# Experts of a mixture layer: tokens gathered two experts at a time from split copies, outputs scattered two at a time, gate and up columns in units of 512

## The chip, the cores and the metric

One Trainium2 chip, one core. The metric is the device time of one execution of the whole program in microseconds (us). The kernel before was run three times.

## What is computed

Two transformer blocks on 256 tokens of width 1024, all float32, each of depth 2. The change touches one stage only, the feed-forward part of layer 1 of the first block, a mixture of eight experts:

```python
def swiglu(x, wg, wu, wd):
    return (jax.nn.silu(x @ wg) * (x @ wu)) @ wd

logits = h @ router                        # 256 x 8
top_logits, top_idx = lax.top_k(logits, 2)
gates = softmax(top_logits)
# for every expert e: the tokens that chose it, in order
ys = swiglu(xs_e, wg[e], wu[e], wd[e])     # 1024 -> 2816 -> 1024
out[token] += gate * ys
h = layer_norm(ALPHA * h + out)
```

Each expert has 3 x 1024 x 2816 float32 weights, 34.6 MB; the eight together are 277 of the 504 MB that the program reads.

## The kernel before, in words

**Weights.** All weights pass through one stream of 1 MB loads (`Stream`, `sync_weights`, line 330): five buffers `raw`, filled by SyncE's queue as they come free. Each load is two pieces of 128 x 1024. ScalarE casts a piece to float32r (`w_high`, line 344), VectorE subtracts to get the rest (`w_low`, line 355); there are four pairs (`PAIRS`). TensorE forms each product from three float32r matmuls, high x high, high x low and low x high (`three`, lines 375 to 377); a piece of the experts takes 6 of them, 512 columns wide: two feature tiles x 3 for gate and up, two halves x 3 for down. ScalarE may cast a piece once TensorE is done with the piece four earlier, so the pipeline is paced by whichever engine is slowest.

**Routing** (`tensor_route`, `scalar_route`, `vector_route`). TensorE transposes `h`, forms the logits, and turns them back; VectorE selects the two largest by token (`sel`), TensorE counts ranks, VectorE gives each token its place among the expert's tokens (`base`). Spin matmuls (line 440) fill TensorE's waits.

**Gather** (`tensor_gather`, line 1183). For each expert VectorE makes a selection matrix `pick` (tokens x 128 slots, line 1147) and the same times the gate, `pickg` (line 1153). TensorE multiplies `h`, tile by tile, with `pick`, all in fp32: 8 feature tiles x 2 token tiles of 128 columns, into banks 6 and 7. An fp32 matmul stands in the trace as two records. ScalarE copies each bank to `moe_xs_high` (line 1203), VectorE subtracts to `moe_xs_low` (line 1160). TensorE then transposes `pickg` (line 1191) and ScalarE copies it to `pickT` (line 1208).

**The expert** (`tensor_expert`). 2816 columns in 11 units of 256. A unit is 4 pieces; each holds 256 gate and 256 up columns of two feature tiles, so a product is 512 wide and gate and up share a bank. ScalarE takes silu of the gate half (line 1322), VectorE multiplies (line 1350), and after the next unit TensorE transposes the 256 hidden columns in two fp32 transposes (line 1268); ScalarE and VectorE split them into `hidT` high and low (lines 1309, 1339). Then 22 down pieces accumulate in banks 4 and 5; ScalarE copies one half of `y` (line 1328), VectorE the other (line 1357).

**Scatter** (`tensor_scatter`, line 1225). Four fp32 matmuls of 512 columns, `pickT` x `y`, one for each token tile and half, alternating in banks 6 and 7; VectorE adds each to `total` (line 1240).

**Order.** The three engines run generators of side work (`Sides`), advanced one step after every second piece. During expert e the scatter of e-1 comes first, then the gather of e+1. The gather of expert 0 stands ahead of the first expert, the scatter of expert 7 behind the last. In expert 1 VectorE also makes a small table for experts with more than 128 tokens (`vector_over`); such experts would be run again in a conditional part (`overflow`).

Of the kernel before, what the change touches and what calls it, by code (L numbers as in the profile page):

```python
# [15 lines left out]
P = 128  # L16
# [42 lines left out]
LAYER_COLS = (2, 3, 0, 1, 4, 5) + tuple(range(8, 20)) + (6, 7) + tuple(range(20, 34))  # L59

# [116 lines left out]
def expert_loads(wg, wu, wd):  # L177
    g, u = (w.rearrange("(k p) n -> p k n", p=P) for w in (wg, wu))
    loads = []
# [37 lines left out]
class Stream:  # L217
# [3 lines left out]
    def __init__(self, k, name, take, loads, raw, pairs):  # L221
        self.loads, self.pieces = loads, 2 * len(loads)
        self.raw = [take(f"raw{i}", CHUNK) for i in range(raw)]
        self.high = [take(f"w_high{i}", PIECE, dt=F32R) for i in range(pairs)]
        self.low = [take(f"w_low{i}", PIECE, dt=F32R) for i in range(pairs)]
        self.landed = [k.sem(f"{name}landed{i}") for i in range(raw)]
# [16 lines left out]
class Chip:  # L243


    def __init__(self, nc, A, const_at, ctx):
# [20 lines left out]
        self.weights = Stream(self, "", self.sb, all_loads(A), RAW, PAIRS)  # L267
# [190 lines left out]
def scalar_transposes(k):  # L458
    q = k.nc.scalar
    base = 4 * k.transposed  # L460
    for b in range(4):
        t, g = divmod(b, 2)
# [512 lines left out]
class MoeArea:  # L975
    def __init__(self, take):
# [6 lines left out]
        self.pick, self.pickg = take("pick", TT * P, TT), take("pickg", TT * P, TT)  # L983
        self.pickT = [take(f"pickT{i}", TT * P, TT) for i in range(2)]
        self.xs = [[take(f"xs_{n}{i}", KT * SLOTS, KT, dt=F32R) for n in ("high", "low")] for i in range(2)]
        self.y = [take(f"y{i}", D) for i in range(2)]
        self.hidT = [take(n, FT * SLOTS, FT, dt=F32R) for n in ("hidT_high", "hidT_low")]
        self.gate_s, self.hid_s = [take(f"gate_s{i}", 256) for i in range(2)], [take(f"hid_s{i}", 256) for i in range(2)]
        self.total = take("total", TT * D, TT)

# [29 lines left out]
def scalar_route(k, m):  # L1020
    A_ = k.nc.scalar
    scalar_transposes(k)
# [55 lines left out]
def vector_gates(k, m):  # L1078
# [3 lines left out]
    def in_turn(inst):  # L1082
# [8 lines left out]
    in_turn(V.tensor_tensor(r["gate"][:, :, 0:E], r["share"], mx[:, 6:8].unsqueeze(2).to_broadcast((P, TT, E)),  # L1091
                            ALU.mult))
# [39 lines left out]

class Turn:


    def __init__(self, m, st, n, column, block, over):
        self.st, self.n, self.column, self.block, self.over = st, n, column, block, over
        self.xs, self.y, self.pickT = m.xs[n % 2], m.y[n % 2], m.pickT[n % 2]
        self.base = N_EXPERT * (n - E) if over else AT_MOE + N_EXPERT * n


def vector_gather(k, m, u):
    V, n = k.nc.vector, u.n
    if n:
        V.wait_ge(k.sem("pickT_turned"), n)
    for t in range(TT):
        V.tensor_scalar(m.pick[:, t, :], k.rank, m.base[:, u.block, t, u.column], m.r["sel"][:, t, u.column],
                        ALU.is_equal, ALU.mult).then_inc(k.sem("picked"), 1)
    if n == 0:
        vector_gates(k, m)  # L1150
    V.wait_ge(k.sem("picked"), 2 * n + 2)
    for t in range(TT):
        V.tensor_scalar(m.pickg[:, t, :], m.pick[:, t, :], m.r["gate"][:, t, u.column], None, ALU.mult).then_inc(
            k.sem("weighed"), 1)
    yield
    for g in range(2):
        yield
        V.wait_ge(k.sem("xs_high"), 2 * n + g + 1)
        at = (slice(None), slice(4 * g, 4 * g + 4))
        V.tensor_tensor(u.xs[1][at], k.banks[6 + g].rearrange("p (k s) -> p k s", k=4), u.xs[0][at].bitcast(F32),  # L1160
                        ALU.subtract).then_inc(k.sem("xs_low"), 1)
        yield
    yield
    yield


def tensor_gather(k, m, u):
    T, n = k.nc.tensor, u.n
    yield
    T.wait_ge(k.sem("picked"), 2 * n + 2)  # L1170
    for g in range(2):
        if u.over:
            T.wait_ge(k.sem("added"), 4 * n)
        elif n >= 2:
            T.wait_ge(k.sem("added"), 4 * (n - 2) + 3 + g)
        elif n == 1 and g == 0:
            T.wait_ge(k.sem("pickT_made"), 1)
        elif n == 1:
            T.wait_ge(k.sem("xs_low"), 2)
        for i in range(4):  # L1180
            for t in range(TT):
                kk = 4 * g + i
                mm = T.matmul(k.banks[6 + g][:, i * P:(i + 1) * P], k.h[:, t, kk * P:(kk + 1) * P], m.pick[:, t, :],  # L1183
                              start=(t == 0), stop=(t == TT - 1))
        mm.then_inc(k.sem("xs_gathered"), 1)
        yield
        yield
    T.wait_ge(k.sem("weighed"), 2 * n + 2)
    T.wait_ge(k.sem("xs_low"), 2 * n + 1)
    for t in range(TT):  # L1190
        mm = T.transpose(k.banks[6][:, t * P:(t + 1) * P], m.pickg[:, t, :], k.shared_const("ident"))
    mm.then_inc(k.sem("pickT_turned"), 1)
    yield
    yield


def scalar_gather(k, m, u):
    A_, n = k.nc.scalar, u.n
    yield
    for g in range(2):  # L1200
        yield
        A_.wait_ge(k.sem("xs_gathered"), 2 * n + g + 1)
        A_.copy(u.xs[0][:, 4 * g:4 * g + 4, :], k.banks[6 + g].rearrange("p (k s) -> p k s", k=4)).then_inc(
            k.sem("xs_high"), 1)
        yield
    yield
    A_.wait_ge(k.sem("pickT_turned"), n + 1)
    A_.copy(u.pickT, tile2(k.banks[6][:, 0:2 * P])).then_inc(k.sem("pickT_made"), 1)
    yield


def tensor_scatter(k, m, u):
    T, n = k.nc.tensor, u.n
    T.wait_ge(k.sem("y_made_act"), n + 1)
    T.wait_ge(k.sem("y_made_dve"), n + 1)
    for i in range(4):
        t, half = divmod(i, 2)
        if i == 0:
            ahead = n + 1 < E
            T.wait_ge(k.sem("pickT_made"), n + 2 if ahead else n + 1)  # L1220
        elif i == 1:
            T.wait_ge(k.sem("xs_low"), 2 * (n + 2 if ahead else n + 1))
        else:
            T.wait_ge(k.sem("added"), 4 * n + i - 1)
        T.matmul(k.banks[6 + half], u.pickT[:, t, :], u.y[:, half * 512:(half + 1) * 512], start=True,  # L1225
                 stop=True).then_inc(k.sem("scattered"), 1)
        yield
    yield


def vector_scatter(k, m, u):
    V, n = k.nc.vector, u.n
# [1125 lines left out]
```

## Time and profile before

| | us |
|---|---|
| median of 3 runs | 2194.89 |
| range of the runs | 2194.32 to 2195.77 |
| the profiled execution, its time | 2194.44 |
| the profiled execution, its span (first to last instruction) | 2193.1 |
| busy in the span: TensorE | 2157.5 |
| VectorE | 1557.6 |
| ScalarE | 1321.9 |
| GpSimd | 37.4 |
| stage of the experts, first product to last | 430.2 to 1223.0 |

The profile is one execution. TensorE's matmuls are pipelined: a record of 512 columns lasts 0.39 us while the next starts 0.23 after it, so the cost of a matmul is read from the starts of neighbours, not from its duration. PE is TensorE, PEld its weight load, DVE VectorE, ACT ScalarE, POOL GpSimd, SP SyncE. In waits, "A <- B" is A idle until B.

### The profile page before, as it was taken

Reading aid. Unit: us, or ns where it says so; the run is one execution under the profiler, and the core shown is the slowest. Engines: PE = TensorE matmul, PEld = TensorE weight load, DVE = VectorE, ACT = ScalarE, POOL = GpSimd, SP = SyncE. Lnnn points to the kernel's source line nnn. Section 1 sums busy time; section 2 is a strip of 40 time slices with the busy share of each in tenths; the row PEclk is TensorE's granted clock in tenths of the full one; section 3 lists DMA queues with packets and bytes.
Section 4 is the critical chain, followed back from the end, with each engine's and each line's share of the span. In section 5 each row is a group of like instructions: output and inputs, shape, how many; then the busy total and the mean of one; then the engine's idle time right before and its main releaser. Section 6 shows DMA issues by size and latency. Waiting matters only on the chain.

```text
span 2193.1 us, 32402 instructions
## 1 busy us (share of the span) xinstructions
PE 2157.5 (98%) x13432; PEld 1924.3 (88%) x13432; DVE 1557.6 (71%) x1852; ACT 1321.9 (60%) x1594; POOL 37.4 (2%) x42
## 2 busy tenths in 40 slices
PE   7999999999999999999999899999999999999998
PEld 6899989787888888887878799998998999998986
DVE  5565565699989898989999776566554576666554
ACT  4544436477777787777778474574553654755543
POOL 0000000000000000000000000000110000000100
PEclk9999999999999999999999999999999999999999
DMA  8355554399999999999999555644655555544652
GB/s 280 130 195 184 190 169 139 131 341 353 343 347 355 325 372 319 367 334 367 334 354 373 183 181 166 192 135 135 201 194 192 173 185 162 178 135 154 191 193 77
DMA packets 386073, 511.49 MB, mean 233 GB/s; under 512 B 13056, under 2 KB 343936, under 8 KB 385920
## 3 DMA queue, kind: packets, MB, share of 16 engines
q1 hardware_dynamic: 380944, 498.64, 68.6%
q10 hardware_dynamic: 4976, 10.70, 1.5%
q8 instruction: 109, 1.79, 0.3%
q14 instruction: 44, 0.36, 0.0%
HBM read 503.53 MB, written 1.05 MB: 230 GB/s over the span
## 4 chain that ended last, share of the span: by engine, by line
PE 95%; DVE 3%; issue 1%; DMA 0%; ACT 0%; DVEq 0%; ACTq 0%
PE bank L375 28%; PE bank L377 28%; PE bank L376 28%; PE bank L1183 1%; PE bank L1616 1%; PE bank L1225 1%; PE bank L402 1%; PE bank L1268 1%; PE bank L440 1%; PE bank L408 1%; DVE h L538 1%; DVE h L534 1%; DVE stats L527 1%; PE bank L1879 0%; PE bank L1855 0%
## 5 line engine op out<-in xcount | busy, mean ns | idle before, releaser
L355 DVE TENSOR_TENSOR w_low<-raw,w_high 128x1024 fp32r<-128x1024 f32 x938 | 1127.9, 1223 | 428.7 <-ACT w_high L344 416.8
L344 ACT CAST w_high<-raw 128x1024 fp32r<-128x1024 f32 x938 | 970.4, 1050 | 451.9 <-PE bank L377 429.4
L375 PE MATMUL bank<-x_high,w_high 128*128 128x256 f32 x1712 | 484.5, 283 | 0.0
L376 PE MATMUL bank<-x_low,w_high 128*128 128x256 f32 x1712 | 481.0, 281 | 0.0
L377 PE MATMUL bank<-x_high,w_low 128*128 128x256 f32 x1712 | 480.9, 281 | 0.0
L375 PEld LDWEIGHTS bank<-x_high,w_high 128*128 128x128 f32 x1712 | 322.6, 188 | 0.4
L376 PEld LDWEIGHTS bank<-x_low,w_high 128*128 128x128 f32 x1712 | 322.7, 188 | 0.2
L377 PEld LDWEIGHTS bank<-x_high,w_low 128*128 128x128 f32 x1712 | 322.6, 188 | 0.0
L375 PE MATMUL bank<-w_high,moe_xs_high 128*128 128x512 f32 x704 | 291.0, 413 | 1.3 <-DVE moe_xs_low L1160 1.3
L377 PE MATMUL bank<-w_high,moe_xs_low 128*128 128x512 f32 x704 | 275.6, 392 | 0.0
L376 PE MATMUL bank<-w_low,moe_xs_high 128*128 128x512 f32 x704 | 274.9, 390 | 0.0
L375 PEld LDWEIGHTS bank<-w_high,moe_xs_high 128*128 128x128 f32 x704 | 132.3, 188 | 30.6 <-issue 4.8
L376 PEld LDWEIGHTS bank<-w_low,moe_xs_high 128*128 128x128 f32 x704 | 132.6, 188 | 29.3 <-issue 5.0
L377 PEld LDWEIGHTS bank<-w_high,moe_xs_low 128*128 128x128 f32 x704 | 132.1, 188 | 28.4
L375 PE MATMUL bank<-w_high,moe_hidT_high 128*128 128x512 f32 x352 | 138.3, 393 | 0.0
L377 PE MATMUL bank<-w_high,moe_hidT_low 128*128 128x512 f32 x352 | 137.1, 389 | 0.0
L376 PE MATMUL bank<-w_low,moe_hidT_high 128*128 128x512 f32 x352 | 137.1, 389 | 0.0
L375 PE MATMUL bank<-w_high,x_high 128*128 128x256 f32 (+1 forms) x448 | 134.4, 300 | 0.0
L376 PE MATMUL bank<-w_low,x_high 128*128 128x256 f32 (+1 forms) x448 | 132.4, 296 | 0.0
L377 PE MATMUL bank<-w_high,x_low 128*128 128x256 f32 (+1 forms) x448 | 132.4, 295 | 0.0
L375 PE MATMUL bank<-w_high,mlp_hid_high 128*128 128x512 f32 x256 | 99.8, 390 | 0.0
L376 PE MATMUL bank<-w_low,mlp_hid_high 128*128 128x512 f32 x256 | 99.6, 389 | 0.0
(316 smaller groups left out, 2792.1 us busy)
## 6 DMA issues: line engine op xcount, KB each, us to landing
raw<-in_moe_wg SPq DMA_DIRECT2D x176, 512.0 KB, 5.2
raw<-in_moe_wu SPq DMA_DIRECT2D x176, 512.0 KB, 6.7
raw<-in_moe_wd SPq DMA_DIRECT2D x88, 1024.0 KB, 6.8
raw<-in_w_in SPq DMA_DIRECT2D x84, 1024.0 KB, 5.7
raw<-in_w_up SPq DMA_DIRECT2D x32, 1024.0 KB, 5.4
raw<-in_w_down SPq DMA_DIRECT2D x32, 1024.0 KB, 4.9
raw<-in_w_out SPq DMA_DIRECT2D x16, 1024.0 KB, 4.9
raw<-in_ffn_wg SPq DMA_DIRECT2D x11, 1024.0 KB, 5.2
```

The costliest lines, as they stand in the source:

```text
L344: q.copy(high, raw).then_inc(st.cast, 1)
L355: q.tensor_tensor(low, raw, high.bitcast(F32), ALU.subtract).then_inc(st.low_made, 1)
L375: T.matmul(out, stationary[0], moving[0], start=start, stop=False, skip_group_check=True)
L376: T.matmul(out, stationary[0], moving[1], start=False, stop=False, skip_group_check=True)
L377: return T.matmul(out, stationary[1], moving[0], start=False, stop=stop, skip_group_check=True)
L402: T.matmul(out[:, j, :], w[:, kk, j * P:(j + 1) * P], k.x[0][:, i, :], start=(i == 0 and j == 0 and w is piece[0]), stop=False, skip_group ...
L408: mm = T.matmul(out[:, j, :], piece[0][:, kk, j * P:(j + 1) * P], k.x[1][:, i, :], start=False, stop=(i == KT - 1), skip_group_check=True)
L440: k.nc.tensor.matmul(k.banks[bank][:, 0:2 * P], k.shared[:, 0:P], k.shared[:, 0:2 * P], start=True, stop=True)
L527: V.bn_stats(st[:, i, :], src[:, i * 512:(i + 1) * 512]).then_inc(own.sem, 1)
L534: V.scalar_tensor_tensor(out=h[:, t, :], in0=src, scalar=mv[:, 0:1], in1=gains[:, 0, :], op0=ALU.subtract, op1=ALU.mult).then_inc(own.sem, 1)
L538: V.scalar_tensor_tensor(out=h[:, t, :], in0=h[:, t, :], scalar=rstd, in1=gains[:, 1, :], op0=ALU.mult, op1=ALU.add).then_inc(k.sem("norme ...
L1183: mm = T.matmul(k.banks[6 + g][:, i * P:(i + 1) * P], k.h[:, t, kk * P:(kk + 1) * P], m.pick[:, t, :], start=(t == 0), stop=(t == TT - 1))
```

## The change

- **Tokens split once.** In the routing ScalarE casts `h` to float32r (`h_high`, two copies of 128 x 1024, one behind each token tile's transposed copies), GpSimd subtracts to `h_low` (two instructions).
- **Gather by pairs** (0,1), (2,3), (4,5), (6,7). `pick` is float32r and holds both experts, 256 columns. Eight fills a pair: two feature tiles of `h_high`, then the same of `h_low`, each 2 x 2 matmuls of 256 columns. The high fill gives the high part of the gathered tokens and the low fill the low part, so ScalarE copies both (two copies of 256 columns a fill, one for each expert) and VectorE subtracts nothing. The first gather uses four banks, the others two (6 and 7); they run in experts 1, 3 and 5, one fill a step, from the second step on. An expert's first four pieces wait for the fills that they read. The gathered tokens lie in `k.x` and one more place.
- **Gates.** `pickg` is gone. After a pair's gather TensorE transposes `pick` as it is and forms the gates by slot, with a one-column fp32 matmul for each token tile; ScalarE copies both. `y` is scaled by the gate when ScalarE (high) and VectorE (low) read it, both halves on both engines, as float32r.
- **Scatter by pairs**, in experts 2, 4 and 6, expert 6 alone in expert 7, expert 7 behind the last. A quarter of a pair is four float32r matmuls of 512 (two experts, high and low). The last one runs its high parts first, over four banks.
- **Units of 512** (five, and one of 256). A gate piece is 512 gate columns of two feature tiles, then come the up pieces; a load is one transfer with rows of 2 KB in HBM where it was two with rows of 1 KB. ScalarE takes silu at the fifth piece of the unit, VectorE multiplies at the first of the next, four transposes follow at its fifth, into the gate's bank.
- The stream's buffers for the conditional part are no longer allocated there.

The core of the diff:

```diff
 def expert_loads(wg, wu, wd):
...
-    for j in range(FT // 2):
-        cols = slice(j * 256, (j + 1) * 256)
-        for ks in (slice(0, 4), slice(4, 8)):
-            loads.append(Load(4, (ALL, slice(0, 256), g[:, ks, cols]), (ALL, slice(256, 512), u[:, ks, cols])))
+    for at, width in UNITS:
+        if width == 512:
+            loads += [Load(4, (ALL, ALL, w[:, ks, at:at + 512])) for w in (g, u) for ks in halves]
...
 def scalar_route(k, m):
-    scalar_transposes(k)
+    for t in range(TT):
+        scalar_transposes(k, (t,))
+        A_.copy(m.split[0][:, t, :], k.h[:, t, :]).then_inc(k.sem("h_high"), 1)
...
 def gpsimd_route(k, m):
+    for t in range(TT):
+        k.nc.gpsimd.wait_ge(k.sem("h_high"), t + 1)
+        k.nc.gpsimd.tensor_tensor(m.split[1][:, t, :], k.h[:, t, :], m.split[0][:, t, :].bitcast(F32),
+                                  ALU.subtract).then_inc(k.sem("h_low"), 1)
...
+def tensor_gather(k, m, group, scatters, banks):
+    T.wait_ge(k.sem("picked"), TT * (last + 1))
...
+    for fill in range(FILLS):
+        pair, w = divmod(fill, 2)
+        bank = k.banks[banks[fill % len(banks)]]
+        if fill >= len(banks):
+            T.wait_ge(k.sem("xs_made"), group[0].xs_made(fill - len(banks)))
+        for j in range(2):
+            kk = 2 * pair + j
+            for t in range(TT):
+                mm = T.matmul(bank[:, j * width:(j + 1) * width], m.split[w][:, t, kk * P:(kk + 1) * P],
+                              m.pick[:, t, 0:width], start=(t == 0), stop=(t == TT - 1))
...
+def scalar_gather(k, m, group, g, banks):
...
+        for i, u in enumerate(group):
+            A_.copy(u.xs[w][:, 2 * pair:2 * pair + 2, :], bank[:, :, i, :]).then_inc(k.sem("xs_made"), 1)
...
+def tensor_pickT(k, m, group):
+    T.wait_ge(k.sem("gates"), 1)
+    T.wait_ge(k.sem("xs_made"), group[0].xs_made(FILLS - 1))
+    for i, u in enumerate(group):
...
+        for t in range(TT):
+            T.transpose(bank[:, t * P:(t + 1) * P], pick[:, t, :], k.shared_const("ident"))
...
+        for t in range(TT):
+            gate = m.over_gate[:, t:t + 1] if u.over else m.r["gate"][:, t, u.column]
+            mm = T.matmul(bank[:, S:S + 1], pick[:, t, :], gate, start=(t == 0), stop=(t == TT - 1))
...
+def tensor_scatter(k, m, group, gathered):
...
+        parts = [(u, w) for u in group for w in range(2)]
+        for n, (u, w) in enumerate(parts):
+            mm = T.matmul(k.banks[banks[i]], u.pickT[:, t, :], u.y[w][:, half * 512:(half + 1) * 512], start=(n == 0),
+                          stop=(n == len(parts) - 1))
...
 def tensor_expert(k, m, u, sides):
...
+    for j, (_, width) in enumerate(UNITS):
+        for part in range(width // 64):
+            if part == 4:
+                if j:
+                    turn(j - 1)
             piece = tensor_piece(k, st)
-            if j == 0 and part == 0:
-                T.wait_ge(k.sem("xs_low"), 2 * n + 2)
+            if j == 0 and part < 4:
+                T.wait_ge(k.sem("xs_made"), u.xs_made(2 * part + 1))
             if j >= 2 and part == 0:
-                T.wait_ge(k.sem("expert_gated"), 11 * n + j - 1)
+                T.wait_ge(k.sem("hidT_low"), hidden(n, j - 2))
+            out = k.banks[2 * (j % 2) + part // 4]
...
 def scalar_expert(k, m, u, sides):
...
+            scalar_casts(k, st, at + ahead)
+            if part == 4:
+                gate(j, at)
+                if j:
+                    turn(j - 1)
...
+    for half in range(2):
+        A_.activation(u.y[0][:, half * 512:(half + 1) * 512], k.banks[4 + half], ACT.Copy, scale=u.slot_gate).then_inc(
+            k.sem("expert_y_high"), 1)
...
 def vector_expert(k, m, u, sides):
...
+            vector_lows(k, st, at + ahead)
+            if part == 0 and j:
+                gated(j - 1, at)
+            if part == 4 and j:
+                turn(j - 1)
```

## Rows read from the trace of the kernel before

**Rows 1.** The page, the chain that ended last, by engine.
```profile
PE 95%; DVE 3%; issue 1%; DMA 0%; ACT 0%; DVEq 0%; ACTq 0%
```
**Rows 2.** Busy time by stretch; last columns: granted clock, DMA share, GB/s.
```profile
430.00:1223.00 793.00, 792.74 (x3638) 646.60 (x3638) 725.62 (x808) 606.90 (x732) 0.00 (x0) 1.00 1.03 347
493.00:515.00 22.00, 22.00 (x101) 18.15 (x100) 20.54 (x20) 17.40 (x20) 0.00 (x0) 1.00 1.01 382
517.00:537.00 20.00, 20.00 (x85) 15.70 (x84) 18.06 (x22) 14.55 (x17) 0.00 (x0) 1.00 1.10 349
```
**Rows 3.** Waits, 430 to 1228 us: us in total, times, longest.
```profile
ACT w_high L344 <- PE bank L377: 142.9, 324, 2.4
...
PEld bank L375 <- DVE w_low L355: 1.7, 7, 0.2
```
**Rows 4.** TensorE's timeline, a group of hidden transposes: start, us, instruction.
```profile
546.59 0.39 PE L377 MATMUL bank<-w_high,moe_xs_low 128*128 128x512 f32 x1
546.83 0.38 PE L1268 MATMUL bank<-shared,moe_hid_s 128*128 128x128 f32 x2
...
547.28 0.39 PE L376 MATMUL bank<-w_low,moe_xs_high 128*128 128x512 f32 x1
```
**Rows 5.** The same, half a gather.
```profile
557.25 0.40 PE L377 MATMUL bank<-w_high,moe_xs_low 128*128 128x512 f32 x1
557.49 1.95 PE L1183 MATMUL bank<-moe_pick,h 128*128 128x128 f32 x16
...
559.50 0.40 PE L376 MATMUL bank<-w_low,moe_xs_high 128*128 128x512 f32 x1
```
**Rows 6.** The same, a quarter of a scatter.
```profile
529.16 0.39 PE L377 MATMUL bank<-w_high,moe_xs_low 128*128 128x512 f32 x1
529.39 1.02 PE L1225 MATMUL bank<-moe_y,moe_pickT 128*128 128x512 f32 x2
...
530.48 0.40 PE L376 MATMUL bank<-w_low,moe_xs_high 128*128 128x512 f32 x1
```
**Rows 7.** The same, float32r matmuls of 256 columns in a later stage.
```profile
1559.91 0.28 PE L375 MATMUL bank<-x_high,w_high 128*128 128x256 f32 x1
1560.03 0.28 PE L376 MATMUL bank<-x_low,w_high 128*128 128x256 f32 x1
```
**Rows 8.** The same, fp32 matmuls of 8 columns in the routing.
```profile
422.96 0.37 PE L1014 MATMUL bank<-moe_sel,shared 128*128 128x8 f32 x2
423.18 0.37 PE L1015 MATMUL bank<-moe_sel,shared 128*128 128x8 f32 x2
```
**Rows 9.** The same, the first gather and the first product.
```profile
425.01 3.73 PE L1183 MATMUL bank<-moe_pick,h 128*128 128x128 f32 x32
...
430.23 0.47 PE L375 MATMUL bank<-w_high,moe_xs_high 128*128 128x512 f32 x1 [1.27 <-DVE moe_xs_low L1160]
```
**Rows 10.** Groups of instructions, 430 to 1223 us: busy us, mean ns, idle before.
```profile
L355 DVE TENSOR_TENSOR w_low<-raw,w_high 128x1024 fp32r<-128x1024 f32 x529 | 632.1, 1223 | 65.7 <-ACT w_high L344 54.4
L344 ACT CAST w_high<-raw 128x1024 fp32r<-128x1024 f32 x527 | 545.6, 1054 | 144.0 <-PE bank L377 142.9
...
L1203 ACT CAST moe_xs_high<-bank 128x512 fp32r<-128x512 f32 x14 | 8.1, 578 | 0.0
...
L1147 DVE TENSOR_SCALAR moe_pick<-first_const,moe_base,moe_sel 128x128 f32<-128x128 f32 x14 | 4.2, 345 | 0.0
```
**Rows 11.** VectorE's timeline in the routing; GpSimd's one large group of the program.
```profile
413.71 1.28 DVE L538 SCALAR_TENSOR_TENSOR h<-h,stats,gains 128x1024 f32<-128x1024 f32 x1
...
L2203 POOL TENSOR_TENSOR mlp_relu<-mlp_relu 128x512 f32<-128x512 f32 x32 | 33.3, 1040 | 724.2 <-ACT mlp_relu L2169 724.2
```
**Rows 12.** The timeline behind the last expert.
```profile
1222.58 0.39 PE L377 MATMUL bank<-w_high,moe_hidT_low 128*128 128x512 f32 x1
...
1223.93 0.68 DVE L1357 COPY moe_y<-bank 128x512 f32<-128x512 f32 x1
...
1228.61 0.69 DVE L1240 TENSOR_TENSOR moe_total<-moe_total,bank 128x512 f32<-128x512 f32 x1 [0.17 <-PE bank L1225]
```

More of the change, by code:

```diff
@@ L217, with __init__ @@
 class Stream:
-    def __init__(self, k, name, take, loads, raw, pairs):
+    def __init__(self, k, name, loads, raw, high, low):
         self.loads, self.pieces = loads, 2 * len(loads)
[L223 to L226, printed above, removed]
+        self.raw, self.high, self.low = raw, high, low
+        self.landed = [k.sem(f"{name}landed{i}") for i in range(len(raw))]
         self.cast, self.used = k.sem(name + "cast"), k.sem(name + "used")
@@ L1167, in tensor_gather @@
[L1167 to L1171, printed above, removed]
-        if u.over:
[L1173 to L1180, printed above, removed]
-            for t in range(TT):
-                kk = 4 * g + i
-                mm = T.matmul(k.banks[6 + g][:, i * P:(i + 1) * P], k.h[:, t, kk * P:(kk + 1) * P], m.pick[:, t, :],
-                              start=(t == 0), stop=(t == TT - 1))
+        self.first, self.company = (n, 1) if over else (n - n % 2, 2)
@@ L1246, in no_scatter, with unit_tiles, unit_bank @@
         yield
-def in_order(*work):
-    for g in work:
-        yield from g
-LAST_TURN = 2
+QUARTERS = [(*divmod(i, 2), bank) for i, bank in enumerate(SCATTER_BANKS)]
+LAST_QUARTERS = [(t, half, LAST_SCATTER_BANKS[2 * t + half]) for half in range(2) for t in range(TT)]
+LAST_TURNS = {1: len(UNITS) - 2, 4: len(UNITS) - 1}
+LAST_COPIES = {2: len(UNITS) - 2, 5: len(UNITS) - 1}
+def unit_tiles(j):
+    at, width = UNITS[j]
+    return at // P, width // P
+def unit_bank(k, j):
+    return k.banks[2 * (j % 2)]
@@ L1323, in scalar_expert, with gate @@
[L1323 to L1328 removed]
+    last = len(UNITS) - 1
+    def gate(j, used):
+        A_.wait_ge(st.used, used)
+        if j >= 2:
+            A_.wait_ge(k.sem("hid_turned"), hidden(n, j - 2))
+        A_.activation(m.hid_s[j % 2][:, 0:UNITS[j][1]], unit_bank(k, j)[:, 0:UNITS[j][1]], ACT.Silu).then_inc(
+            k.sem("expert_gate"), 1)
@@ new lines, in scalar_expert @@
+    for i in range(FT):
+        scalar_casts(k, st, at + i + ahead)
+        if i == 0:
+            gate(last, at)
+        if i in LAST_COPIES:
+            turn(LAST_COPIES[i])
+    A_.wait_ge(k.sem("slot_gated"), n + 1)
+    if n >= 2:
+        A_.wait_ge(k.sem("scattered"), 4 * scatter_of(n - 2) + 4)
+    A_.wait_ge(st.used, u.base + N_EXPERT)
+    for half in range(2):
+        A_.activation(u.y[0][:, half * 512:(half + 1) * 512], k.banks[4 + half], ACT.Copy, scale=u.slot_gate).then_inc(
+            k.sem("expert_y_high"), 1)
@@ new lines, in vector_expert @@
+    for i in range(FT):
+        vector_lows(k, st, at + i + ahead)
+        if i == 0:
+            gated(last, at)
+        if i in LAST_COPIES:
+            turn(LAST_COPIES[i])
+    for half in range(2):
+        cols = slice(half * 512, (half + 1) * 512)
+        V.wait_ge(k.sem("expert_y_high"), 2 * n + half + 1)
+        V.scalar_tensor_tensor(out=u.y[1][:, cols], in0=k.banks[4 + half], scalar=u.slot_gate,
+                               in1=u.y[0][:, cols].bitcast(F32), op0=ALU.mult, op1=ALU.subtract).then_inc(
+            k.sem("expert_y_low"), 1)
```

383 lines of the change are left out of this document (205 added, 178 removed).

## The prediction

> **What bounds the kernel now.** I read four views in this order. First the chain that ended last: TensorE holds 95% of it [rows 1], so work taken off any other engine brings nothing by itself. Then the busy time by stretch. The experts run from 430 to 1223 us; there TensorE is busy 792.7 of 793 us, VectorE 726 and ScalarE 607, the granted clock is full, and the DMA share stands at 1.03 with 347 GB/s [rows 2]. So TensorE sets the pace, and three other resources follow close behind. Third, the waits: ScalarE waited 142.9 us for TensorE to free a weight pair, while TensorE's weight load waited 1.7 us in all for the low parts of the weights [rows 3]. The weight pipeline is driven by TensorE; a TensorE instruction removed here shortens the stage, until one of the others takes over.
>
> Fourth, the timeline, for what TensorE does besides the products with weights. Each expert has 22x2x2x3 + 22x2x3 = 396 products 512 columns wide, one every 0.227 us. 8x396x0.2275 = 721 us; the other 72 us of the stage are four kinds of side work, read as the time between two products less the two regular steps of 0.454:
> - a group of two hidden transposes: 547.28 - 546.59 - 0.454 = 0.236 us [rows 4], 88 groups, 20.8 us;
> - half a gather, 8 fp32 matmuls that stand as 16 records: 559.50 - 557.25 - 0.454 = 1.80 us [rows 5], 14 in the stage, 25.2 us (the first expert's gather lies ahead of it);
> - a quarter of a scatter, one fp32 matmul in two records: 530.48 - 529.16 - 0.454 = 0.87 us [rows 6], 28 in the stage, 24.2 us;
> - two transposes of the gated selection, as a hidden group: 7 x 0.236 = 1.7 us.
> Together 71.9 us.
>
> **The change, part by part, on TensorE.**
> Gather. A pair of experts takes 8 fills of 4 matmuls, float32r and 256 columns wide: 32 matmuls. Such a matmul with weights steps at 1560.03 - 1559.91 = 0.12, over many 0.118 us [rows 7]: 3.8 us a pair, three pairs in the stage, 11.3. Gain 13.9.
> Scatter. Three pairs with 4 quarters of 4 float32r matmuls of 512, and expert 6 alone with 4x2: (48+8) x 0.227 = 12.7. Gain 11.5.
> Hidden transposes. The number of transposes stays; there are 40 groups of four and 8 of two. One more transpose costs what one fp32 record steps, 0.11 us (0.22 for two, [rows 8]): 40 x (0.236+0.22) + 8 x 0.236 = 20.1. Gain 0.7.
> Selection. Four groups in the stage (the first is now inside it), each 4 transposes (0.44), 4 fp32 matmuls of one column that give the gates by slot, and 0.13 for the change of kind. No matmul of one column is in the trace; the nearest, 8 columns wide, takes 0.22 [rows 8]. It can hardly cost more, and could cost next to nothing (0.03) if columns alone counted; I take 0.22, since rows 8 are already nearly without columns. 4 x (0.44+0.88+0.13) = 5.8 against 1.7. Loss 4.1 (0.9 at the other end).
> Sum on TensorE: 13.9 + 11.5 + 0.7 - 4.1 = 22.0 us.
>
> **Start of the stage.** Now TensorE gathers from 425.01 and the first product starts at 430.23, after ScalarE's copy and VectorE's subtraction in turn [rows 9]. After: two more selections on VectorE (2x0.345, [rows 10]) delay the start by 0.7; 32 matmuls take 3.8; with four banks the last fills wait for 8 copies of 256 columns. A copy of 512 takes 0.578 [rows 10]; 256 lie between 0.29 and 0.58, I take 0.35, as most of a short copy is fixed. The last fill then ends near 429.7: gain 0.5 (between -1.3 and 0.7). The split of the tokens: the two ScalarE copies of 1024 columns (1.05 each, as the casts of rows 10) fall where ScalarE waits and push only its loads of the gains, which nobody needs before the end of the stage, 1 us back; the two subtractions on GpSimd, whose queue holds nothing else there, at 1.04 for 512 columns some 2.1 each [rows 11], end 4 us ahead of the gather. The first of them overlaps the last normalising instruction of VectorE at 413.71 [rows 11] by some 0.9 us. No row shows the two engines together, so this costs 0 to 0.9; I take 0.3, since the overlap is part of one instruction. By the Trainium skill (GPSIMD Engine Reference, § Specifications) GpSimd shares its SBUF interfaces with VectorE and contends with instructions that have two SBUF inputs, which this one has; by that the term would be nearer 0.9 than 0.
>
> **End of the stage.** Now TensorE ends at 1222.97, VectorE's half of y starts at 1223.93 and the last addition at 1228.61, 6.3 us later [rows 12]. After, ScalarE makes both high halves (2x0.58, [rows 10]), VectorE the low halves behind its last low part (from 1224.0, 2x0.69), the last four additions follow without a wait between them (4x0.69): 1228.2 against 1229.3. Gain 1.1 (0 to 1.5).
>
> **New waits.** (a) The selections of a pair are made at the second piece of experts 1, 3 and 5, and the gather asks for them two pieces later, 4 x 1.36 = 5.4 us after the expert began. VectorE has before that 0.2 on the way, 0.58 for ScalarE's half and 2x0.69 for y, two low parts (2x1.22) and 4x0.345: about 6.0 us, less the overlap of neighbouring instructions. I take 0.5 a time (0 to 1.0). (b) The transposes of the selection stand at the tenth step, one step behind the last fill, and ask for its copies: cast 1.05, two copies 0.7 and 0.2 on the way, against a piece of 1.36. 0.6 a time (0.2 to 1.5). Three times both: 3.3 us. Behind these waits TensorE's next piece is queued, nothing else; ScalarE and VectorE use the time.
> (c) At the fifth piece of a unit ScalarE has a cast, a silu and a hidden copy, both now 512 wide: 1.05+0.58+0.58. Its next cast ends about 3.1 us after the piece began, the low part 4.4 us after, and TensorE wants it at 5.4. It is covered by 1.0 us; cost 0. (d) VectorE is busy 726/8 = 90.7 us an expert now. Two token subtractions and two additions of 512 columns go (4x0.69), one low half of y comes (0.69): 88.6 of 96.8 us, the same share as now, no new bound.
> (e) DMA. SyncE issues one transfer of 1 MB instead of two of 512 KB for 20 of 22 loads. Gate and up rows are 1 KB in HBM now, 2 KB after, in those 20; down rows are 4 KB. Where 1 KB loads are behind, they come at 349 GB/s with a share of 1.10; the down loads keep 382 at 1.01 [rows 2]. TensorE wants 1.049 MB each 2.83 us = 371 GB/s between side work. 2 KB rows lie between 349 and 382 GB/s or above; I take 370, so the five buffers cover it, cost 0 (0 to 5). Here the trace contradicts a rule: the Trainium skill (DMA: Bandwidth & Descriptors, § Where 436 GB/s comes from) has HBM bind near 358 GB/s for a core; the 276.8 MB of the experts would take 773 us by it, about the length that I forecast, so it would leave the sum nearly where it is, but the 382 above is over it.
>
> **Sum.** 22.0 + 0.5 - 0.3 + 1.1 - 3.3 = 20.0 us. The profiled execution took 2194.44 us, span 2193.1. After: span 2173.1, time 2174.4. It stands 0.45 under the median and inside the three runs, so **2174.5 us**.
>
> **Rivals.**
> 1. *DMA becomes the bound*: if 2 KB rows bring no more than 349 GB/s, 22 loads take 66.1 us and 11 down loads 29.9, 96.0 an expert; that is under my mean of 96.8, but experts without gather (0 and the even ones) run short by 1 to 2 us each, so up to 5 us: 2179. For: the share of 1.10. Against: the down loads. 8%.
> 2. *Late beats*: VectorE is close to full, and the waits (a), (b) are 2 us or more and drag a few pieces behind them, or units wait 0.1 to 0.2 each: 6 to 12 us back, 2183. For: the cover of 1.0 us in (c). Against: only 1.7 us of such waits now [rows 3]. 14%.
> 3. *The gather doesn't get its rate*: if float32r matmuls with the split tokens step at 0.22 like fp32 of 256 columns, 96 x 0.1 = 9.8 us stay: 2184. Against: rows 7, same type and width. 3%.
> 4. *Slower than before*: the fifth piece of the 48 units. If the wide silu, hidden copy and subtraction bring the low part not 1.0 us early but later than 0.42 us after TensorE wants it, 48 x 0.42 = 20 us are gone; at 0.6 late it is 2203. It needs 1.6 us more on a path of 4.4, against rows 10. 4%.
> Forecast 71%, between 2171 (no waits) and 2178.
>
> The range: below, no waits and a free gate matmul, 2174.5 - 3.3 - 3.2 = 2168; above, through rivals 1 to 3, 2185. Left out are rival 4 and the far ends. A change under 0.2% (4 us) can't be told from none here. Faster 0.94, same 0.02, slower 0.04.
>
> **What would show it.** Right: expert period 96.3 to 97.3 us against 99.1; gather steps of 0.12, scatter quarters of 0.23 a matmul; idle time of TensorE under 5 us in the stage, ahead of the gather and the selection transposes; first product near 429.7; VectorE's tail as above. Wrong: TensorE waiting for low parts at every unit (rival 4), SyncE's loads landing after ScalarE wants them (rival 1), the stage's TensorE work not near 771 us.

## The result and the profile after

The changed kernel takes **2190.16 us** (median of 18 runs, 2189.84 to 2191.45), the kernel before 2194.65 us (18 runs, 2194.14 to 2195.77). The ratio is 0.998, 95% interval 0.9972 to 0.9987: faster by 4.5 us, where 20 were forecast and the range ended at 2185. The direction held, the size did not. The profiled execution has a span of 2189.1 us.

The page's chain of after, by engine: TensorE still holds it, as in [rows 1].
```profile
PE 94%; DVE 4%; issue 1%; ACT 1%; DMA 0%; DVEq 0%; ACTq 0%
```
Busy time by stretch, columns as in [rows 2]. TensorE is busy 788 of 790 us here too, VectorE and ScalarE have slack, and the DMA share fell from 1.03 to 0.98. So none of the other resources took over.
```profile
430.00:1220.00 790.00, 788.13 (x3542) 637.59 (x3542) 710.15 (x689) 616.09 (x706) 0.00 (x0) 1.00 0.98 349
```
The waits of 400 to 1240 us. ScalarE still waits for TensorE to free a weight pair, longer than before [rows 3]. TensorE's own waits are the two forecast ones: the gather for its selection (L1220) and the selection's transposes (L1247).
```profile
ACT w_high L349 <- PE bank L382: 167.6, 417, 1.3
...
PEld bank L1247 <- issue: 2.5, 3, 0.8
PEld bank L1220 <- DVE moe_pick L1191: 2.4, 4, 0.6
```
From the first to the last product start, the stage took 430.23 to 1222.58 before, 792.3 us. After it takes 429.60 to 1220.20, 790.6 us; forecast were 774. Gather and scatter did get cheaper, as TensorE's timeline of after shows, one stretch below the other (start, us, instruction):
```profile
425.68 0.73 PE L1220 MATMUL bank<-moe_pick,moe_h_high 128*128 128x256 f32 x4
...
429.12 0.64 PE L1220 MATMUL bank<-moe_pick,moe_h_low 128*128 128x256 f32 x4
429.60 0.39 PE L380 MATMUL bank<-w_high,x_high 128*128 128x512 f32 x1
...
434.97 0.40 PE L382 MATMUL bank<-w_high,x_high 128*128 128x512 f32 x1
435.20 0.38 PE L1247 MATMUL bank<-shared,moe_pick 128*128 128x128 f32 x2
435.42 0.50 PE L1252 MATMUL bank<-moe_gate,moe_pick 128*128 128x1 f32 x4
435.79 0.42 PE L1247 MATMUL bank<-shared,moe_pick 128*128 128x128 f32 x2
...
610.75 0.40 PE L381 MATMUL bank<-w_low,moe_hidT_high 128*128 128x512 f32 x1
...
612.85 0.39 PE L381 MATMUL bank<-w_low,moe_hidT_high 128*128 128x512 f32 x1
...
629.41 0.40 PE L1278 MATMUL bank<-moe_y_high,moe_pickT 128*128 128x512 f32 x1
...
630.34 0.39 PE L380 MATMUL bank<-w_high,moe_xs 128*128 128x512 f32 x1
```
A fill of the gather takes 0.48 us for four matmuls, a quarter of a scatter 630.34 - 629.41 = 0.93 us for four (the other three are left out, as are rows wherever dots stand). Now the part that I did not look at again: 610.75 and 612.85 are nine products apart, so one takes 2.10/9 = **0.2333 us**. The kernel before, at the same place, eleven rows of which these are the first and the last:
```profile
610.70 0.39 PE L376 MATMUL bank<-w_low,moe_hidT_high 128*128 128x512 f32 x1
...
612.97 0.39 PE L377 MATMUL bank<-w_high,moe_hidT_low 128*128 128x512 f32 x1
```
Ten steps in 2.27 us, 0.227 each. The same instruction, type and shape, with the clock full in both, costs 6.6 ns more (0.2333 - 0.2267, the latter from several steps in a row), and there are 8x396 = 3168 of them. The groups say it too, in the mean duration of one. Of the kernel after (first the experts' hidden values, then their tokens in the first tile of `k.x`, where 64 of the 328 belong to another stage, then their tokens in the tile of their own; the fourth group is the MLP's, which the change doesn't touch):
```profile
L381 PE MATMUL bank<-w_low,moe_hidT_high 128*128 128x512 f32 x352 | 139.2, 395 | 0.0
...
L381 PE MATMUL bank<-w_low,x_high 128*128 128x512 f32 x328 | 129.5, 395 | 0.0
...
L381 PE MATMUL bank<-w_low,moe_xs 128*128 128x512 f32 x176 | 69.6, 395 | 0.0
...
L381 PE MATMUL bank<-w_low,mlp_hid_high 128*128 128x512 f32 x256 | 99.6, 389 | 0.0
```
Of the kernel before, where both values stood already:
```profile
L376 PE MATMUL bank<-w_low,moe_hidT_high 128*128 128x512 f32 x352 | 137.1, 389 | 0.0
...
L376 PE MATMUL bank<-w_low,ffn_hid_high 128*128 128x512 f32 x88 | 34.8, 395 | 0.0
...
L376 PE MATMUL bank<-w_low,x_high 128*128 128x512 f32 x64 | 25.3, 395 | 0.0
```
A mean record of 389 ns goes with a step of 226.7, one of 395 with 232 to 234. What sets which of the two a product gets was the question for the experiments.

### The profile page after: what moved, and what is told of

Its sections match the earlier page's. It is cut to its first block, busy times and chain, and to the rows that moved or that the text cites. A ratio compares the mean times of both kernels' runs of the same rounds, so it can differ in the third digit from the quotient of the medians.

```text
span 2189.1 us, 31792 instructions
## 1 busy us (share of the span) xinstructions
PE 2151.9 (98%) x13336; PEld 1915.5 (88%) x13336; DVE 1543.9 (71%) x1736; ACT 1336.1 (61%) x1580; POOL 42.8 (2%) x44
## 3 DMA queue, kind: packets, MB, share of 16 engines
HBM read 503.53 MB, written 1.05 MB: 230 GB/s over the span
## 4 chain that ended last, share of the span: by engine, by line
PE 94%; DVE 4%; issue 1%; ACT 1%; DMA 0%; DVEq 0%; ACTq 0%
PE bank L380 28%; PE bank L382 28%; PE bank L381 28%; PE bank L1744 1%; PE bank L407 1%; PE bank L1341 1%; PE bank L1220 1%; PE bank L413 1%; PE bank L1278 1%; PE bank L445 1%; DVE h L543 1%; DVE h L539 1%; DVE stats L532 1%; PE bank L2007 0%; PE bank L1983 0%
## 5 line engine op out<-in xcount | busy, mean ns | idle before, releaser
L360 DVE TENSOR_TENSOR w_low<-raw,w_high 128x1024 fp32r<-128x1024 f32 x938 | 1137.2, 1223 | 442.7 <-ACT w_high L349 422.5
L380 PE MATMUL bank<-w_high,x_high 128*128 128x256 f32 (+1 forms) x712 | 239.7, 337 | 0.0
L381 PE MATMUL bank<-w_low,x_high 128*128 128x256 f32 (+1 forms) x712 | 236.6, 332 | 0.0
L382 PE MATMUL bank<-w_high,x_low 128*128 128x256 f32 (+1 forms) x712 | 236.6, 332 | 0.0
L380 PEld LDWEIGHTS bank<-w_high,x_high 128*128 128x128 f32 x712 | 133.8, 188 | 15.0 <-issue 0.5
L382 PEld LDWEIGHTS bank<-w_high,x_low 128*128 128x128 f32 x712 | 133.7, 188 | 15.0
L381 PEld LDWEIGHTS bank<-w_low,x_high 128*128 128x128 f32 x712 | 133.8, 188 | 14.3 <-issue 0.5
L380 PE MATMUL bank<-w_high,x_low 128*128 128x512 f32 x264 | 105.3, 399 | 0.0
L382 PE MATMUL bank<-w_high,x_high 128*128 128x512 f32 x264 | 104.2, 395 | 0.0
L381 PE MATMUL bank<-w_low,x_low 128*128 128x512 f32 x264 | 104.2, 395 | 0.0
```

The source lines that it names most:

```text
L360: q.tensor_tensor(low, raw, high.bitcast(F32), ALU.subtract).then_inc(st.low_made, 1)
L380: T.matmul(out, stationary[0], moving[0], start=start, stop=False, skip_group_check=True)
L381: T.matmul(out, stationary[0], moving[1], start=False, stop=False, skip_group_check=True)
L382: return T.matmul(out, stationary[1], moving[0], start=False, stop=stop, skip_group_check=True)
```

## The experiments

In all these products the weight piece is the moving operand (512 columns), the tokens or the hidden values are the stationary one (128x128). The tiles lie one behind the other in SBUF, the chip's working memory, in the order in which the program allocates them, so each start address is a sum of the sizes ahead of it. The change adds two small tiles (`slot_gate`, `over_gate`) ahead of `moe_xs` and `moe_hidT` and puts the tokens of two experts in three into `k.x`. **Theory A**: the step depends on how far the stationary tile's start stands from the weight tile's, modulo some power of two. Columns of 128 or 512 floats keep that distance for every slice of a tile. **Rivals**: the width of the loads, contention by VectorE or DMA, the new order of the work. A "pad" below is an empty tile that only moves what follows; its size is given in floats of 4 bytes. Distances to the weight tiles in bytes modulo 256, from the addresses, with the step of the products as it came out in the runs (the median of three steps in a row):
```
tile                         before  after  e1   e2,e6  e3   e4   e11  e5,e7,e8  e9
moe_hidT                     0       64     128  0      64   128  0    0         0
moe_xs                       0       64     128  0      64   128  0    0         0
experts' tokens in k.x       -       224    224  224    -    160  160  0         0
mlp_hid                      0       0      0    0      0    64   64   0         0
ffn_hid, mixer_mix           32      32     32   32     32   96   96   32        0

distance 0                   226.7 ns
distance 32, 64, 96, 128, 160, 224   232.0 to 234.3 ns
```

**e1: the experts' tiles 64 bytes further** (after, in the expert area).
```diff
         self.slot_gate, self.over_gate = ...
+        take("pad", 16)
```


> Theory (offsets): a 512-column float32r matmul steps at 226.7 ns where weights (moving) and tokens or hidden (stationary) start at the same byte offset modulo 128, and at 233.3 ns where not. 64 bytes of padding bring the third place of the gathered tokens, y and hidT from offset 96 to 32, that of the weight pieces (their distance becomes 128 bytes modulo 512); two of three places stay in k.x, at offset 0. 8x132 down products and 2x264 of gate and up (experts 2 and 5) become 6.6 ns shorter, and 64 of the scatters: 10.9 us, time 2179.3. Down products read 389 ns long, not 395. Rival (the offset counts modulo 256 or 512): no change, 2190. Rival (the step depends on the longer stage, DMA rate or banks, not on addresses): no change, 2190.

Measured: 2189.03 us beside 2194.66 for the kernel before, ratio 0.9974 (0.9964 to 0.9984). 10.9 us less than the change were expected, 1.1 came. On average over all neighbouring products the step on `moe_hidT` went from 233.3 to 232.5 ns only. The hoped-for modulus of 128 bytes, by which this distance is zero, falls.

**e2: 448 bytes instead of 64**, a distance of zero modulo 512.
```diff
+        take("pad", 112)
```


> The same as e1 with 448 bytes of padding, so that weights and hidT agree modulo 512. Theory (offsets modulo 128): as e1, 2179.3. Modulo 256 or 512: this one 2179.3 and e1 2190. Rival (not addresses): both 2190.

Measured: 2180.90 us, ratio 0.9938 (0.9921 to 0.9954). Nothing but an empty tile was added, and 9.3 us came back. The groups of this kernel show where: hidden and `moe_xs` products are fast, those on `k.x` are not.
```profile
L381 PE MATMUL bank<-w_low,moe_hidT_high 128*128 128x512 f32 x352 | 137.2, 390 | 0.0
L381 PE MATMUL bank<-w_low,x_high 128*128 128x512 f32 x328 | 129.6, 395 | 0.0
...
L381 PE MATMUL bank<-w_low,moe_xs 128*128 128x512 f32 x176 | 68.7, 390 | 0.0
```

**e3: the kernel before, spoilt by 64 bytes.**
```diff
         self.counts = take("counts", E)
+        take("pad", 16)
```


> The kernel before with 64 bytes of padding ahead of the selection matrices; nothing else changes, all 3168 products of the experts get stationary tiles at offset 96 where the weights are at 32. Theory (offsets): 3168 x 6.6 ns = 20.9 us slower, 2215.5. Rival (the step has to do with the new gather, the units of 512, the banks or the DMA): no change, 2194.7.

Measured: 2212.35 us, ratio 1.0081 (1.0064 to 1.0098): 17.7 us slower with the old gather, scatter and loads untouched. So neither the width of the loads nor the new order of the work is needed for the slow step. The groups of this kernel:
```profile
L376 PE MATMUL bank<-w_low,moe_xs_high 128*128 128x512 f32 x704 | 278.5, 396 | 0.0
L376 PE MATMUL bank<-w_low,moe_hidT_high 128*128 128x512 f32 x352 | 139.3, 396 | 0.0
...
L376 PE MATMUL bank<-w_low,mlp_hid_high 128*128 128x512 f32 x256 | 99.6, 389 | 0.0
```
The price is below 3168 x 6.6 ns = 20.9 us, because the first products behind side work had a slow step in the kernel before too. Averaged over all neighbouring products, the step on `moe_xs` rose from 228.2 to 233.5 ns and that on `moe_hidT` from 226.9 to 233.4. 2112 x 5.3 + 1056 x 6.5 ns = 18.1 us, against the 17.7 measured.

**e4: the weights moved instead** (after; `pad_behind` moves what follows by another 64 bytes).
```diff
+        self.sb("pad_ahead", 16)
         self.weights = Stream(...)
+        self.sb("pad_behind", 16)
         self.used = self.weights.used
```


> The changed kernel with the weight buffers alone moved by 64 bytes (padding ahead and 64 behind, all later areas move by 128). Theory (relative offset counts): weights and hidT now agree at 96, experts 10.5 us faster (down, and gate and up of experts 2 and 5); the down products of the two last feed-forward stages, whose hidden tiles stay at 32, lose 768 x 6.6 ns = 5.1 us and read 395 instead of 389 ns long: 2184.8. Rival (the stationary tile's own offset counts, 32 is the fast one): nothing moves, 2190, and those down products keep 389 ns.

Measured: 2196.21 us, ratio 1.0007 (0.9997 to 1.0017); 2184.8 were expected. The expert part of the expectation rested on the modulus of 128 and failed as in e1; these products stand at a distance of 128 and step at 232.0. But the MLP's products, whose code and tiles' order are untouched, lost their fast step, as forecast:
```profile
L383 PE MATMUL bank<-w_low,mlp_hid_high 128*128 128x512 f32 x256 | 101.2, 395 | 0.0
```
On average it rose from 226.8 to 233.4 ns, which makes 5.1 us for 768 products. The rest of what e4 stands above the change comes mainly from products of another width: 1152 of 256 columns, with `k.x` stationary, rose from 117.7 to 120.9 ns, 3.7 us, while some others got a little faster.

**e6: 192 bytes**, a distance of 256.
```diff
+        take("pad", 48)
```


> e2 with 192 bytes of padding in place of 448: weights and hidT are 256 bytes apart modulo 512. If offsets count modulo 256, as e2: 2180.9, hidT products step at 226.7 ns. If modulo 512: as the changed kernel or e1, 2189 to 2190, and 232 to 234 ns.

Measured: 2180.91 us, ratio 0.9937 (0.992 to 0.9953), the same as e2. The modulus is 256 bytes.

**e11: is it the distance or the tile's own address?** Up to here every fast stationary tile stood at 160 modulo 256. This is e4 with the expert tiles moved after the weights, so that they stand at 224.
```diff
+        take("pad", 32)
```


> Kernel e4 (weights 64 bytes further, the experts' own tiles at distance 128 from them, 2196.2 us) with one more pad of 128 bytes, so that moe_xs and moe_hidT agree with the weights modulo 256 again, but both now stand 64 bytes from where they stood in the fast kernels. Theory A, it is the relative distance of the two tiles that counts: their step goes from 232 to 226.7 ns. Products on hidT are 8x132 = 1056, on moe_xs (experts 2 and 5) 2x264 = 528; 1584 x 5.3 ns = 8.4 us: 2187.8 us. Theory B, the stationary tile's own address counts (it must stand at 160 modulo 256, as in every fast run so far) or the weights' own address does: the step stays at 232 or above and the time at 2196. Products on mlp_hid and on x stay at 233 in both.

Measured: 2188.48 us, ratio 0.9971 (0.996 to 0.9982), 7.7 us less than e4; both tiles step at 226.7. Theory A stands, and the own address falls. The groups of e11, expert products fast and MLP slow, the reverse of the kernel after:
```profile
L383 PE MATMUL bank<-w_low,moe_hidT_high 128*128 128x512 f32 x352 | 137.3, 390 | 0.0
...
L383 PE MATMUL bank<-w_low,mlp_hid_high 128*128 128x512 f32 x256 | 101.2, 396 | 0.0
...
L383 PE MATMUL bank<-w_low,moe_xs 128*128 128x512 f32 x176 | 68.6, 390 | 0.0
```

**e5: every place of the experts' tokens at distance zero** (e2, and the tokens in `k.x` start 32 bytes into a wider tile).
```diff
+        self.x_wide = [self.sb(n, KT * S + 128, F32R) for n in ("x_high", "x_low")]
+        self.x = [v[:, 0:KT * S].rearrange("p (k s) -> p k s", k=KT) for v in self.x_wide]
...
-        places = [flat(k.x[0]), flat(k.x[1]), take("xs", 2 * KT * SLOTS, dt=F32R)]
+        places = [*(v[:, 8:8 + KT * S] for v in k.x_wide), take("xs", 2 * KT * SLOTS, dt=F32R)]
```


> The changed kernel with 448 bytes of padding as in e2, and k.x's two tiles 512 bytes longer, so that the experts' two places in them can start 32 bytes in, where they agree with the weight pieces modulo 512; the other stages use k.x where they did. Theory (offsets modulo 256 or 512): the 1584 gate and up products of the six experts 0, 1, 3, 4, 6 and 7 too step at 226.7 ns, 10.5 us under e2's 2180.9: 2170.4. That leaves the forecast's sum of parts (2174.5) as right within some us, with nothing else lost. Rival (DMA is the bound once the products are faster): 1 to 5 us of it come back as waits of ScalarE for landed weights, 2172 to 2175. Rival (not addresses): as e2, 2181.

Measured: **2172.08 us** (2171.87 to 2172.52), before 2194.91, ratio 0.9895 (0.9879 to 0.9912). This is the change as I had priced it, with the step that I had assumed: 22.8 us faster, where 20.0 were forecast. It lies 1.7 us above the 2170.4 of the theory and inside the range that the expectation gave to the DMA rival. But ScalarE has no wait for landed weights in this trace, and e7 below makes the loads worse without a cost. The step on the tokens in `k.x` fell from 233.2 to 227.5 ns on average, less than the 6.6 assumed: 1584 x 5.7 = 9.0 us, against the 8.8 by which e5 is faster than e2. TensorE's timeline in e5, the first and the last of eleven rows, 2.26 us for ten steps:
```profile
610.67 0.39 PE L383 MATMUL bank<-w_high,moe_hidT_low 128*128 128x512 f32 x1
...
612.93 0.39 PE L381 MATMUL bank<-w_high,moe_hidT_high 128*128 128x512 f32 x1
```

**e7: e5 with gate and up loaded as two parts of 256 columns**, rows of 1 KB as before the change.
```diff
-            loads += [Load(4, (ALL, ALL, w[:, ks, at:at + 512])) for w in (g, u) for ks in halves]
+            loads += [Load(4, (ALL, slice(0, 256), w[:, ks, at:at + 256]), (ALL, slice(256, 512), w[:, ks, at + 256:at + 512]))
+                      for w in (g, u) for ks in halves]
```


> e5 with each load of 512 gate or up columns issued as two transfers of 256 columns, rows of 1 KB in HBM as before the change. Theory (TensorE is the bound, loads are covered by five buffers): within 2 us of e5, 2170 to 2172, loads landing later than e5's. Rival (DMA close to the bound): 22 loads at 3.0 us and 11 at 2.6 to 2.7 are 95 to 96 us an expert against some 96 of TensorE, so 3 to 8 us over e5.

Measured: 2172.35 us, ratio 0.9898 (0.9882 to 0.9915), no difference from e5. The length of the rows shows in the DMA's share and rate and not in the time. A stretch of e5 in which only gate and up pieces are on the way:
```profile
450.00:472.00 22.00, 22.00 (x102) 18.21 (x101) 20.93 (x20) 17.89 (x20) 0.00 (x0) 1.00 1.03 372
```
The same of e7, with a higher share and a lower rate while TensorE is as full, and the stretch in which the down loads (4 KB rows, issued from 478.5 to 507.3) arrive, at 393 GB/s:
```profile
450.00:472.00 22.00, 22.00 (x103) 18.22 (x102) 20.93 (x20) 17.91 (x20) 0.00 (x0) 1.00 1.10 349
493.00:515.00 22.00, 22.00 (x101) 18.21 (x100) 20.23 (x19) 17.57 (x19) 0.00 (x0) 1.00 1.02 393
```

**e8: e5 with the gather and the selection's transposes one piece later**, to take the two new waits away.
```diff
+            yield
             (tensor_gather / scalar_gather)
+            yield
             (tensor_pickT / scalar_pickT)
```


> e5 with the gathers of experts 1, 3 and 5 one step later on TensorE and ScalarE, and the transposes of their selections one more. Theory: TensorE's waits for the selections (2.5 us in four, 0.6 of it ahead of the stage) and for the last copies of the gathered tokens (1.3 us in three) go, 2 to 3 us under e5: 2168. Rival (these waits only take the place of others, a low part of the weights is late next): no change against e5.

Measured: 2169.84 us, ratio 0.9886 (0.987 to 0.9903), 2.2 us less than e5. In e5 the waits of TensorE's weight load were these:
```profile
PEld bank L1222 <- DVE moe_pick L1193: 2.8, 4, 0.8
...
PEld bank L1249 <- issue: 2.6, 3, 0.9
```
In e8 neither stands among the larger waits, and a smaller one for low parts is new:
```profile
PEld bank L381 <- DVE w_low L361: 1.6, 3, 0.6
```

**e9: e8 with the first block at distance zero too** (the mixer's and the FFN's down products).
```diff
+            take("pad", 56)    # behind the constants of the first area
...
-        take("pad", 112)
+        take("pad", 56)
```


> e8, and in the first block the mixers' and the dense feed-forward's hidden tiles moved by 224 bytes, to where they agree with the weight pieces modulo 256 (the experts' tiles keep their offset). Theory (offsets modulo 256): 22x12 + 2x8x12 = 456 products of 512 columns step at 226.7 instead of 233.3 ns, 3.0 us under e8: 2166.8. Rival: these stages wait for something else, no change, 2169.8.

Measured: **2167.97 us** (2167.8 to 2168.28), ratio 0.9878 (0.9862 to 0.9893): the best version, 26.6 us under the kernel before and 22.2 under the change. Against e8 it is 1.9 us, where 3.0 were expected. The group of the FFN now has the fast duration, against 395 before:
```profile
L382 PE MATMUL bank<-w_low,ffn_hid_high 128*128 128x512 f32 x88 | 34.3, 389 | 0.0
```

**e10: the same move of the first block in the kernel before.**
```diff
+            take("pad", 56)    # behind the constants of the first area
...
+        take("pad", 8)         # behind self.counts, keeps the experts at zero
```


> The kernel before with the same move of the first block's tiles alone (the experts' tiles keep their offset modulo 256). Theory: 3.0 us under the kernel before, 2191.7. Rival: 2194.7.

Measured: 2192.78 us, ratio 0.9992 (0.9983 to 1.0001), an interval that includes no difference. The trace has the fast step there, and the first gather starts at 422.93 instead of 425.01, 2.1 us earlier. By the averages over all neighbours (233.5 to 227.0 on 264 products, 233.5 to 228.1 on 192) it should be 2.7, not the 3.0 that I had expected from medians. The medians differ by 1.8 us, close to the 1.9 of e9. Where the rest goes isn't settled.

## Why the prediction was wrong, point by point

**The step that failed** is the first one, and a change of it wasn't priced at all. The term "8x396x0.2275 = 721 us", with its "one every 0.227 us", was read in the kernel before and carried over to the kernel after, as a property of the instruction. It is one of the instruction and of where its two operands lie. The new small tiles move `moe_xs` and `moe_hidT` by 64 bytes modulo 256 and the pairs' tokens go to `k.x` at 224. All 3168 products got the slow step, and the term came to 3168 x 0.2333 = 739.1 us. The loss can be read from e5, which takes just this back (and a little on the 56 matmuls of the scatters, whose `y` moved too): 2190.16 - 2172.08 = 18.1 us. Without it the forecast, 2174.5, would have stood 2.4 us above the time. The prediction's own test said so: "the stage's TensorE work not near 771 us" was to show it wrong, and TensorE is busy 788. The warning lay in the trace of before, in the same engine, type and width: 395 ns in the FFN against 389 in the experts.

**Gather, scatter, hidden transposes, selection** (22.0 us): right as a sum within 1.5 us. The stage is 790.6 us; 0.2 for its last product and less 3168 x 0.2333 = 739.1, that leaves 51.7 us of side work with its waits. Forecast were 71.9 - 22.0 + 3.3 = 53.2. A fill takes 0.48 (0.47 forecast), a quarter of four 0.93 (0.91). The gates' matmuls of one column cost a little less than taken: four records, two matmuls, in 435.79 - 435.42 = 0.37 us, 0.18 each, where those of 8 columns took 0.22 [rows 8].

**Start of the stage** (gain 0.5): the first product stands at 429.60, forecast was 429.7. That is close in part by luck: this execution was already 0.42 us behind at the last normalising instruction (414.13 against 413.71), so counted from there the gain is 1.05. The gather began 11.55 us behind that instruction, 11.30 before, so the two more selections cost it 0.25 and not 0.7. The eight fills don't wait for the copies; all but the first are 0.48 us apart. ScalarE starts a copy of 256 columns each 0.27 us at first, where 0.35 was taken:
```profile
426.45 0.37 ACT L1234 CAST x_high<-bank 128x256 fp32r<-128x256 f32 x1 [3.20 <-PE bank L1220]
426.72 0.38 ACT L1234 CAST x_low<-bank 128x256 fp32r<-128x256 f32 x1
```

**GpSimd's subtractions** (loss 0.3): the overlap that I had priced didn't happen, for a reason that I had missed. The timeline of VectorE in after, the last normalising instruction:
```profile
414.13 1.28 DVE L543 SCALAR_TENSOR_TENSOR h<-h,stats,gains 128x1024 f32<-128x1024 f32 x1
```
And that of GpSimd:
```profile
415.48 0.12 POOL L1110 MEMSET moe_sel<- 128x18 f32 x1 [287.28 <-DVE h L543]
...
415.74 2.38 POOL L1113 TENSOR_TENSOR moe_h_low<-h,moe_h_high 128x1024 fp32r<-128x1024 f32 x1
418.26 3.16 POOL L1113 TENSOR_TENSOR moe_h_low<-h,moe_h_high 128x1024 fp32r<-128x1024 f32 x1
```
My words were that its queue "holds nothing else there". It holds the routing's memsets, and they wait for that very instruction; both subtractions are queued behind them. They take 2.38 and 3.16 us (2.1 estimated), and end at 421.4, 4.3 us ahead of the gather. The term is zero. The normalising instruction has the 1.28 us of [rows 11]. The contention that the Trainium skill (GPSIMD Engine Reference, § Specifications) tells of was priced from 0 to 0.9; the two engines' instructions in question never ran side by side, so no run here shows it for them. A little later the engines did meet. VectorE's subtraction of a weight piece, which has two SBUF inputs, in before and in after:
```profile
417.57 1.22 DVE L355 TENSOR_TENSOR w_low<-raw,w_high 128x1024 fp32r<-128x1024 f32 x1
...
417.99 1.22 DVE L360 TENSOR_TENSOR w_low<-raw,w_high 128x1024 fp32r<-128x1024 f32 x1
```
GpSimd was idle beside the first and in its second subtraction beside most of the other. VectorE lost nothing; GpSimd's second subtraction is 0.78 us longer than its first. That fits a contention paid by GpSimd, but no run separates the two to show it.

**End of the stage** (gain 1.1): from the last product to the last addition 1229.30 - 1222.58 = 6.7 us before. All engines' timeline of after:
```profile
1220.20 0.40 PE L382 MATMUL bank<-w_high,moe_hidT_low 128*128 128x512 f32 x1
...
1221.52 1.40 DVE L1460 SCALAR_TENSOR_TENSOR moe_y_low<-bank,moe_slot_gate,moe_y_high 128x512 fp32r<-128x512 f32 x2
...
1223.04 2.48 DVE L1307 TENSOR_TENSOR moe_total<-moe_total,bank 128x512 f32<-128x512 f32 x4
```
The additions end at 1225.52, 5.3 us behind the last product: gain 1.4. The four additions stand as one row without a wait, as forecast.

**New waits** (loss 3.3): both came, where forecast, 2.4 us in four times for (a), one of them ahead of the stage, and 2.5 in three for (b). What they cost in e5 is shown by e8, 2.2 us. A wait of the weight load overlaps the matmuls still running, so the sum of the rows is above the price. (c) and (d) held: no wait for low parts stands among the larger ones, TensorE is full.

**DMA** (e): not the bound, as said. e7 gives back the short rows and costs nothing, though 1 KB rows come at no more than 349 GB/s with a share of 1.10 there too, where the 2 KB rows of e5 come at 372 (370 taken): ScalarE has no wait for landed weights in either. The down loads, with 4 KB rows, came at 393 GB/s over 22 us in e7. The Trainium skill (DMA: Bandwidth & Descriptors, § Where 436 GB/s comes from) has the HBM side bind near 358 GB/s; that row is over it, as the 382 of [rows 2] was. With e5 the stage has its 276.8 MB in 772.5 us, 358 GB/s on average, so that average alone couldn't have told the two apart.

**The rivals**: 1, 2 and 3 didn't happen (share 0.98; no late beats; 0.12 us a gather matmul), and 1 and 2 didn't in e5 either, where TensorE asks for pieces as fast as I had assumed. (In rival 1 the 11 down loads at 382 GB/s are 30.2 us, not 29.9, which changes nothing.) Rival 4 didn't either. My four rivals were all about other resources taking over; the real one, that the bounding instruction itself gets dearer, wasn't among them.

## What to carry to other kernels

When one instruction fills the stage, its duration is the largest term of the sum: before it is carried over, list it by operand in the trace of before. Two values for one shape (389 and 395 ns here) mean that something other than the shape sets it, and the change may flip it. And any edit that adds, drops or moves an SBUF tile moves all the tiles behind it: note start addresses before and after. For float32r products with 512 moving columns, keep the stationary tile at the moving tile's address modulo 256; for other widths look at the trace first. Here it cost unused bytes alone and gave back 18 us, where the whole change had brought 4.5.

## What the runs showed of the hardware

- A float32r matmul of 512 columns steps at 226.7 ns when the starts of its moving and its stationary tile agree modulo 256 bytes, and at 232.0 to 234.3 at each of the six other distances that occurred. On average over all neighbours it was 232.5 at 128 (e1, e4), a little better than the 233.3 at 64 in the changed kernel. Why, the runs don't tell.
- The scatters' matmuls, where `y` moves and `pickT` is stationary, go the same way: a median of 227 ns at distance 0 (e2, e5, e6, e7, e8), and 231 to 235 at 32 (e9), 64 (after, e4), 128 (e1) and 192 (e11), from some 46 steps each.
- For 256 columns the same kind of move changes the step too, and zero is not the fast place: with `k.x` moving and the weights stationary it was 118.3 ns at the usual place and 117.7 in e4; with the weights moving and `k.x` stationary 116.7 and 119.3. The attention outputs, moving over stationary weights, took 120.0 at distance 0 (before) and 117.7 at 64 (e4). Here no experiment looked for the rule.
- Even at distance zero the first products behind other work step slowly. In the kernel before, of the second and third steps on `moe_xs` behind a gather, a scatter or transposes 206 of 230 were over 230 ns, from the tenth on 12 of 962. Those had nothing to lose, which is why the loss is 18 us and not 20.9.
- With TensorE full, loads with rows of 1 KB came at 349 GB/s and a share of 1.10 (e7), with rows of 2 KB at 372 and 1.03 (e5), with rows of 4 KB at up to 393 and 1.02 (e7).
- GpSimd's subtraction of 1024 float32 columns with a float32r result took 2.38 us, and 3.16 when VectorE's subtraction of a weight piece ran beside it; two of 512 columns by [rows 11] would be 2.08.
